# The second queue: every other 1 MB weight load of the FFN issued by ScalarE instead of SyncE

## The chip, the cores and the metric

The kernel runs on the 8 cores of one Trainium2 chip, cores 0 to 3 on one die and 4 to 7 on the other. The cores don't exchange data; each works on its own rows with its own copy of the weights. The time is device microseconds of the slowest core. Three runs of the kernel before gave 896.2, 896.66 and 897.72 us, median 896.66 us.

## The reference, cut to what matters

One inference step of one decoder layer, for a prompt of 256 tokens and 8 samples of 8 tokens. The mixer (a gated recurrence and differential attention, merged by gates) comes first, then the FFN:

```python
mixed = (sigmoid(g_hg) * y_hg + sigmoid(g_da) * y_da) @ w_out
x = x + rms_norm(mixed, norm_mix_post)
h = rms_norm(x, norm_ffn_pre)
gate, up = split(h @ w_ffn_up, 2)             # 2048 x 11264
ffn = (silu(gate) * up) @ w_ffn_down          # 5632 x 2048
x = x + rms_norm(ffn, norm_ffn_post)
```

All weights are float32. A core computes 40 rows (32 of the prompt, 8 of a sample), so in the FFN each weight is fetched once from memory (HBM) and used for few rows.

## The kernel before, in words

**The stream.** All weights are read in one order, STREAM (L85 to L100), in granules of 128 x 1024 float32, 512 KB each: the input projection woven with cache pages, then the branch projections hg0 to da1 (8 granules each), out0 and out1 (16 each), the FFN's up0 to up10 (16 each), down1 and down0 (44 each). From hg0 on, two neighbours of the stream are one load of 1 MB (pair_first, L125). The loads are counted: 176 is the first of hg0, 208 the first of up0, 224 the first of up2, 338 the last pair, and 339 and 340 are single granules of 512 KB. So up0 is loads 208 to 215, up1 216 to 223, down1 296 to 317, down0 318 to 340.

**The slots.** A load goes into slots in SBUF that it takes over from an earlier granule. From out0 on there are 34 slots, 17 pairs, so load n takes the slots of load n-17 (the table SLOT, L114, and PREVIOUS, L137).

**Who issues.** SyncE (SP) runs through the stream in order (L409 to L420): it waits until the slots are free (slot_free, L323; in this part `granule_used`, which TensorE counts up with each granule, L1130), until the load that used the same landing semaphore 20 loads ago has landed (L414), and issues: L418 for a pair, L420 for a single granule. GpSimd issues cache pages and small things on a queue of its own, none of them after x_rows at about 430 us.

**Who uses.** TensorE waits for a granule's landing (has_landed, L338) and multiplies it by the 64 columns of rows kept in SBUF: 4 matmuls of 512 columns in the profile's rows, L1128, 8 for a 1 MB load. Each up set s ends in a small chain: ScalarE waits for the set's last granule and takes a sigmoid (L739), VectorE makes act_rows (L1074, L1077), TensorE transposes these at granule 4 of the next set (turn_hidden, L1384), and ScalarE copies them to hid (hidden_in, L729). Set s+2 of the up sets may write its PSUM bank only after the chain of set s. Before up0, ScalarE runs the norm and, as its last piece, kept_gain(2) (L727), which TensorE serves at granule 8 of up0. After down0 there follow a square sum (L526), a sum over pairs (L1404), a root (L749), a reciprocal (L1085), the scaling (L1088) and the stores (L428).

Of the kernel before, what the change touches and what calls it, by code (L numbers as in the profile page):

```python
# [24 lines left out]
P = 128  # L25
# [38 lines left out]
SETS = {"K0": 8, "dq": 16, "K1": 8, "hq": 16, "F0": 8, "F1": 8, "hgate": 16, "V0": 8, "V1": 8, "ghg0": 16, "I0": 8, "ghg1": 16,  # L64
        "I1": 8, "gda0": 16, "gda1": 16, "hg0": 8, "hg1": 8, "da0": 8, "da1": 8, "out0": 16, "out1": 16}
# [19 lines left out]
STREAM = []  # L85
# [17 lines left out]
NUMBER = {item: n for n, item in enumerate(WEIGHTS)}  # L103
NUMBER.update({item: n for n, item in enumerate(PAGE_ITEMS)})
PLACE = {item: i for i, item in enumerate(STREAM)}
# [3 lines left out]
RING, WIDE, BUFS, EXTRA = 12, 6, 4, 8  # L109
PAIRS_FROM, PAIRS_TO = PLACE["w", "hg0", 0], len(STREAM) - 2  # L110
# [3 lines left out]
SLOT, _order, _at = [], list(range(RING)), 0  # L114
# [7 lines left out]
PAGE_SEMS, LANDINGS = 6, 20  # L122


def pair_first(i):  # L125

    return i - (i - PAIRS_FROM) % 2 if PAIRS_FROM <= i < PAIRS_TO else i


LOADS, _loads = {}, 0  # L130
for _i, _item in enumerate(STREAM):
    if _item[0] == "w":
        if pair_first(_i) == _i:
            _loads += 1
        LOADS[_item] = _loads - 1

PREVIOUS = []  # L137
# [11 lines left out]
def end_of(name):  # L149

    return NUMBER["w", name, SETS[name] - 1] + 1


def build(nc, w_stream, xT, x_pair, ck, cv, st, pt, g_pre, g_rows, hgw, lbl, lamv, table, c_ident, c_hot, c_pair,
          c_pick_s, c_pick_p, c_map, c_part, c_past, c_causal, c_rows, y, k_T, v_T, h_p, h_s):
    with ExitStack() as ctx:  # L156
# [5 lines left out]
        def sem(name):  # L162
            if name not in sems:
                sems[name] = ctx.enter_context(nc.semaphore(name))
            return sems[name]
# [88 lines left out]
        at_sq.close()  # L254
        at_tok = ExitStack()
        v_tok = [sb(f"v_tok{n}", [rows, HEADS * DV], F32, at_tok) for n, (_, rows) in zip("ABC", TOK)]
        i_tok = [sb(f"i_tok{n}", [rows, HEADS * DV], F32, at_tok) for n, (_, rows) in zip("ABC", TOK)]

        at_x = ExitStack()
# [17 lines left out]
        a_T = s_all[0:ROWS, KEYS - 512:KEYS]  # L277
        s_own = bias_p
        pT_own = [by_key[0:rows, 256 * n:256 * n + 256] for n, (_, rows) in enumerate(TOK)]
        at_s.close()  # L280
        at_tok.close()
# [8 lines left out]
        def two_slots(j):  # L290

            for more, count in ((raw_near, RING), (raw_wide, WIDE), (raw_split, 2 * BUFS), (raw_extra, EXTRA)):
                if j < count:
                    return more[:, j:j + 2, :].rearrange("p a n -> p (a n)")
                j -= count
# [19 lines left out]
        landed = [sem(f"landed{j}") for j in range(LANDINGS)]  # L315
# [7 lines left out]
        def slot_free(eng, i):  # L323

            before = PREVIOUS[i]
            if before is None:
                if SLOT[i] >= RING:
                    left = COLUMNS_LEFT if SLOT[i] < RING + WIDE else SPLIT_LEFT if SLOT[i] < RING + WIDE + 2 * BUFS else MIXER_LEFT
                    for name, n in left:
                        eng.wait_ge(sem(name), n)  # L330
                return
            item = STREAM[before]
            if item[0] == "w" and NUMBER[item] < SPLIT:
                eng.wait_ge(lo_ready, NUMBER[item] + 1)
            elif item[0] == "w":
                eng.wait_ge(used, NUMBER[item] + 1)  # L336
            else:
                eng.wait_ge(page_used, NUMBER[item] + 1)  # L338

        def has_landed(eng, item):  # L340
            i, n = PLACE[item], NUMBER[item]
            if item[0] == "w":
                n = LOADS[item]
                eng.wait_ge(landed[n % LANDINGS], 16 * (n // LANDINGS + 1))
            else:
                eng.wait_ge(page_landed[n % PAGE_SEMS], 16 * (n // PAGE_SEMS + 1))
            return raw[SLOT[i]]
# [52 lines left out]
        @block.sync  # L400
        def _(sp):
            sp.dma_start(g_cols[:, :], g_pre).then_inc(sem("gain_landed"), 16)
            def load_x(q):
                blocks = slice(*X_PARTS[q])
                sp.dma_start(x_raw[:, blocks, :], xT[:, blocks, :]).then_inc(sem(f"x_landed{q}"), 16)


            load_x(0)
            for i, item in enumerate(STREAM):  # L409
                if item[0] == "w" and pair_first(i) == i:  # L410
                    n, load = NUMBER[item], LOADS[item]
                    slot_free(sp, i)
                    if load >= LANDINGS:
                        sp.wait_ge(landed[load % LANDINGS], 16 * (load // LANDINGS))  # L414
                    if PAIRS_FROM <= i < PAIRS_TO:
                        slot_free(sp, i + 1)
                        two = bass.AP(w_stream.tensor, n * P * 1024, [[2048, P], [1, 2048]])
                        sp.dma_start(two_slots(SLOT[i]), two).then_inc(landed[load % LANDINGS], 16)  # L418
                    else:
                        sp.dma_start(raw[SLOT[i]][:, :], w_stream[n]).then_inc(landed[load % LANDINGS], 16)  # L420
                if i < len(X_PARTS) - 1:
                    load_x(i + 1)
            for n in range(2):
                sp.wait_ge(sem("y_ready"), n + 1)
                cols = slice(512 * n, 512 * n + 512)
                for b in range(2):
                    rows = slice(LO_AT * b, LO_AT * b + ROWS)
                    sp.dma_start(y[b][:, cols], mixed[rows, cols]).then_inc(sem("y_stored"), 16)  # L428
            sp.wait_ge(sem("y_stored"), 64)
# [65 lines left out]

        @block.scalar
        def _(act):
            def hi(n):
                item = WEIGHTS[n]
                slot = has_landed(act, item)  # L500
                if n >= BUFS:
                    act.wait_ge(used, n - BUFS + 1)
                act.activation(w_hi[n % BUFS][:, :], slot[:, :], ACT.Copy).then_inc(hi_ready, 1)  # L503

            split = Splitter(hi)
            links = [0]

# [17 lines left out]
            def square_sum(dst, src, to):  # L525
                return act.activation(dst, src, ACT.Square, accum_out=to)  # L526
# [202 lines left out]
            def hidden_in(s):  # L729
                act.wait_ge(sem("hid_T"), s + 1)  # L730
                copy(hid[:, 4 * s:4 * s + 4, 0:ROWS].rearrange("p (g k) t -> p g k t", g=2), halves_view(6 + s % 2, 2), "hid_in")

            for s in range(UP_SETS):
                act.wait_ge(used, end_of(f"up{s}"))
                if s:
                    act.wait_ge(sem("act_out"), s)
                else:
                    act.wait_ge(sem("x1_rs"), 1)
                act.activation(sig[0:PACK, :], ps[0:PACK, ROW_BANK[f"up{s}"], 0:256], ACT.Sigmoid,  # L739
                               scale=small2[0:PACK, 3:4]).then_inc(sem("up_sig"), 1)  # L740
                hidden_in(s)

            act.activation(small2[0:1, 7:8], eps_c[0:1, 0:1], ACT.Sqrt)
            for n, name in enumerate(("down1", "down0")):
                act.wait_ge(used, end_of(name))
                square_sum(junk2[0:PACK, 512 * n:512 * n + 512], ps[0:PACK, ROW_BANK[name], :], sums[0:PACK, 4 + n:5 + n]).then_inc(
                    sem("ffn_squared"), 1)
# [823 lines left out]
```

## Time and profile before

| what | value |
|---|---|
| three runs | 896.2 to 897.72 us, median 896.66 us |
| the profiled execution's own time | 902.9 us |
| its span, slowest core (5) | 901.1 us; the other cores 894.4 to 898.9 us |
| TensorE busy | 697.6 us, 77% of the span |
| ScalarE busy | 258.9 us, 29% |
| DMA of the hardware queue q1 | 266.76 MB, 89.4% of the 16 engines' span |
| read from HBM | 285.91 MB |
| 1 MB weight loads | 163, median 33.7 us from issue to landing |

Busy shares are averages over the span. The mixer (to about 480 us) keeps TensorE, VectorE and ScalarE busy; in the FFN (from about 490 us) VectorE and ScalarE have almost nothing to do. "DMA" is the mean busy share of the core's 16 DMA engines, "GB/s" what they moved.

### The profile page before, as it was taken

To read this page: it belongs to the slowest core of one execution; us is meant where nothing else is said; L and a number is where in the kernel's file an instruction comes from. 1 tells how busy PE (TensorE), PEld (TensorE's weight loads), DVE (VectorE), ACT (ScalarE), POOL (GpSimd) and SP (SyncE) were. 2 spreads that over 40 slices of the span, in tenths; PEclk is the share of its full clock that TensorE was granted. 3 is DMA by queue.
4 is the path that set the end of the run, shared out by engine and by line. 5 is a ranking of instruction groups with operands and counts; after the bars stand their busy time and mean duration, and the time that the engine had idled before them with its cause. 6 is when DMAs were issued, how large, how long until landed. Compare 5 with 4: busy or idle time off the path is not lost.

```text
span 901.1 us, 10472 instructions; the slowest of 8 cores (894.4 to 901.1 us)
## 1 busy us (share of the span) xinstructions
PE 697.6 (77%) x4284; PEld 401.4 (45%) x4284; DVE 307.4 (34%) x401; ACT 258.9 (29%) x340; POOL 66.8 (7%) x77
## 2 busy tenths in 40 slices
PE   5788899999999999868766866665667665666665
PEld 5768688888988887522212211111111111111111
DVE  5875877788777877411001000000000000000001
ACT  5764656555566677310001100000000000000000
POOL 0304001310020032300000000000000000000000
PEclk9899999999999999969998999999999999999999
DMA  8999999999989999999999999999999999999995
GB/s 247 273 337 281 333 305 296 310 333 321 336 277 314 337 306 330 297 343 330 332 339 339 343 328 339 340 334 331 343 341 331 335 343 339 333 339 340 339 332 193
DMA packets 57336, 289.20 MB, mean 321 GB/s; under 512 B 7489, under 2 KB 7585, under 8 KB 36422
## 3 DMA queue, kind: packets, MB, share of 16 engines
q1 hardware_dynamic: 50168, 266.76, 89.4%
q0 software_dynamic: 7120, 21.77, 7.9%
q8 instruction: 34, 0.56, 0.2%
q14 instruction: 14, 0.11, 0.0%
HBM read 285.91 MB, written 2.57 MB: 320 GB/s over the span
## 4 chain that ended last, share of the span: by engine, by line
DMA 53%; PE 1%; issue 0%; SPq 0%; ACT 0%; DVE 0%; DVEq 0%
DMA raw<-w_stream 51%; DMA h_s<-s 2%; PE ps L1128 1%; SPq L418 0%; DVE mixed L1088 0%; ACT junk L526 0%; DVEq L156 0%; PE ps L1404 0%; ACT small L749 0%; DVE small L1085 0%; SPq L330 0%; SPq L336 0%
## 5 line engine op out<-in xcount | busy, mean ns | idle before, releaser
L1128 PE MATMUL ps<-raw,in_b 128*64 128x512 f32 x832 | 205.2, 623 | 93.9 <-DMA raw<-w_stream 92.3
L756 DVE TENSOR_TENSOR w_lo<-raw,w_hi 128x1024 fp32r<-128x1024 f32 x176 | 209.1, 1221 | 86.2 <-ACT w_hi L503 85.5
L503 ACT ACTIVATE w_hi<-raw 128x1024 fp32r<-128x1024 f32 x176 | 179.1, 1053 | 119.6 <-PE ps L1113 87.7
L1128 PEld LDWEIGHTS ps<-raw,in_b 128*64 128x64 f32 x832 | 54.7, 140 | 233.6 <-DMA raw<-w_stream 142.0
L1113 PE MATMUL ps<-x_hi,w_hi 128*128 128x264 f32 x512 | 134.5, 297 | 16.9 <-ACT w_hi L503 15.8
L1113 PE MATMUL ps<-x_lo,w_hi 128*128 128x264 f32 x512 | 131.1, 290 | 0.0
L1128 PE MATMUL ps<-raw,hid 128*64 128x512 f32 x352 | 85.0, 603 | 49.9 <-DMA raw<-w_stream 49.5
L1113 PEld LDWEIGHTS ps<-x_hi,w_hi 128*128 128x128 f32 x512 | 99.1, 194 | 24.6 <-ACT w_hi L503 17.6
L1113 PEld LDWEIGHTS ps<-x_lo,w_hi 128*128 128x128 f32 x512 | 99.5, 194 | 1.2
L1074 DVE SCALAR_TENSOR_TENSOR gu<-ps,small,sig 104x256 f32<-104x256 f32 x11 | 5.3, 484 | 259.3 <-ACT sig L739 259.3
L1118 PE MATMUL ps<-w_lo,pack_a 128*104 128x512 f32 x224 | 70.8, 397 | 5.5 <-DVE w_lo L756 5.4
L1113 PE MATMUL ps<-x_hi,w_lo 128*128 128x264 f32 x512 | 74.2, 288 | 0.0
L1118 PE MATMUL ps<-w_hi,pack_a 128*104 128x512 f32 x224 | 72.0, 402 | 1.5 <-DVE lo_t L774 1.3
L1128 PEld LDWEIGHTS ps<-raw,hid 128*64 128x64 f32 x352 | 23.4, 136 | 110.8 <-issue 66.4
L1113 PEld LDWEIGHTS ps<-x_hi,w_lo 128*128 128x128 f32 x512 | 68.2, 193 | 0.0
L739 ACT ACTIVATE sig<-ps,small 104x256 f32<-104x256 f32 x11 | 5.2, 476 | 191.0 <-PE ps L1128 191.0
L526 ACT ACTIVATE junk<-ps 128x128 f32<-128x128 f32 (+1 forms) x12 | 4.5, 382 | 168.1 <-PE ps L1128 147.2
L1082 DVE TENSOR_TENSOR x1w<-ps,w_rows 104x512 f32<-104x512 f32 x2 | 1.4, 692 | 133.8 <-ACT junk L526 133.8
L1118 PEld LDWEIGHTS ps<-w_lo,pack_a 128*104 128x104 f32 x224 | 37.0, 168 | 22.3 <-DVE w_lo L756 9.0
L1128 PE MATMUL ps<-raw,in_a 128*64 128x512 f32 x128 | 31.0, 605 | 14.8 <-DMA raw<-w_stream 14.8
L1118 PEld LDWEIGHTS ps<-w_hi,pack_a 128*104 128x104 f32 x224 | 33.8, 169 | 10.1 <-ACT w_hi L503 2.2
L484 POOL DMA_INDIRECT raw<-cv,page_at x16 | 22.1, 1378 | 80.7 <-DVE w_lo L756 59.8
(260 smaller groups left out, 366.5 us busy)
## 6 DMA issues: line engine op xcount, KB each, us to landing
raw<-w_stream SPq DMA_DIRECT2D x163, 1024.0 KB, 33.7
raw<-w_stream SPq DMA_DIRECT2D x178, 512.0 KB, 10.6
x_raw<-xT SPq DMA_DIRECT2D x3, 528.0 KB, 13.0
bias_rows<-bias_vec POOLq DMA_DIRECT2D x1, 848.0 KB, 11.7
x_raw<-xT SPq DMA_DIRECT2D x2, 264.0 KB, 6.7
s<-st POOLq DMA_DIRECT2D x1, 512.0 KB, 17.7
h_p<-s_in POOLq DMA_DIRECT2D x1, 512.0 KB, 10.9
h_s<-s POOLq DMA_DIRECT2D x1, 512.0 KB, 14.4
```

The source lines that it names most:

```text
L484: pool.indirect_dma_start(raw[SLOT[i]][:, :], None, ck if item[0] == "k" else cv, bass.IndirectOffsetOnAxis(ap=page_at[:, item[2]:item[2] ...
L503: act.activation(w_hi[n % BUFS][:, :], slot[:, :], ACT.Copy).then_inc(hi_ready, 1)
L526: return act.activation(dst, src, ACT.Square, accum_out=to)
L739: act.activation(sig[0:PACK, :], ps[0:PACK, ROW_BANK[f"up{s}"], 0:256], ACT.Sigmoid, scale=small2[0:PACK, 3:4]).then_inc(sem("up_sig"), 1)
L756: dve.tensor_tensor(w_lo[n % BUFS][:, :], raw[SLOT[PLACE[WEIGHTS[n]]]][:, :], w_hi[n % BUFS][:, :].bitcast(F32), ALU.subtract).then_inc(lo ...
L1074: chain(dve.scalar_tensor_tensor(gu[0:PACK, :], bank[:, 0:256], small2[0:PACK, 4:5], sig[0:PACK, :], ALU.mult, ALU.mult))
L1082: done(dve.tensor_tensor(x1w[0:PACK, cols], ps[0:PACK, ROW_BANK[name], :], w_rows[0:PACK, 2, cols], ALU.mult), "ffn_out")
L1113: mm = pe.matmul(ps[:, m, 0:T], w[:, c, m, :], x[:, 2 * q + c, :], start=first, stop=last)
L1118: mm = pe.matmul(ps[0:PACK, 4 + b, :], pack_a[:, q, :], w[:, 512 * b:512 * b + 512], start=q == 0 and w is hi_w, stop=q == SETS[name] - 1 ...
L1128: mm = pe.matmul(ps[LO_AT * b:LO_AT * b + WIDE_X, ROW_BANK[name], :], x[:, k0 + q, :], slot[:, 512 * b:512 * b + 512], start=q == 0, stop= ...
```

## The change

A load of the stream is now issued by ScalarE when by_act says so: from ACT_FROM on (granule 2 of up2, load 225) to the last pair, every other pair, which are the odd loads 225, 227, ... 337, 57 of them. SyncE skips these and issues the even ones and the two single granules. ScalarE issues them in loads_before(name), which it calls ahead of its wait for the end of each up set and of down1 and down0. The call issues those of its loads whose slots are freed within that set, each after the same waits as before. In each of the 11 up sets these are four, freed by granules 1, 5, 9 and 13, in down1 eleven and in down0 two.

```diff
+ACT_FROM = PLACE["w", "up0", 0] + RING + WIDE + 2 * BUFS + EXTRA
+
+def by_act(i):
+
+    return ACT_FROM <= i < PAIRS_TO and pair_first(i) == i and (i - PAIRS_FROM) % 4 == 2
...
             for i, item in enumerate(STREAM):
-                if item[0] == "w" and pair_first(i) == i:
+                if item[0] == "w" and pair_first(i) == i and not by_act(i):
                     n, load = NUMBER[item], LOADS[item]
                     slot_free(sp, i)
...
         def _(act):
+            def loads_before(name):
+
+                for i in range(PLACE["w", "up0", 0], len(STREAM)):
+                    if by_act(i) and PLACE["w", name, 0] <= PREVIOUS[i + 1] < PLACE["w", name, 0] + SETS[name]:
+                        n, load = NUMBER[STREAM[i]], LOADS[STREAM[i]]
+                        slot_free(act, i)
+                        slot_free(act, i + 1)
+                        act.wait_ge(landed[load % LANDINGS], 16 * (load // LANDINGS))
+                        two = bass.AP(w_stream.tensor, n * P * 1024, [[2048, P], [1, 2048]])
+                        act.dma_start(two_slots(SLOT[i]), two).then_inc(landed[load % LANDINGS], 16)
+
...
             for s in range(UP_SETS):
+                loads_before(f"up{s}")
                 act.wait_ge(used, end_of(f"up{s}"))
...
             for n, name in enumerate(("down1", "down0")):
+                loads_before(name)
                 act.wait_ge(used, end_of(name))
```

On SyncE, the end of the stream before (raw<-w_stream is a weight load, 128x2048 a pair, y<-mixed the output):

```order
L420 DMA raw<-w_stream 128x1024 x172
L418 DMA raw<-w_stream 128x2048 x163
L420 DMA raw<-w_stream 128x1024 x2
L428 DMA y<-mixed 40x512 x4
L156 UNCONDITIONAL_BRANCH
```

and now:

```order
L428 DMA raw<-w_stream 128x1024 x172
L426 DMA raw<-w_stream 128x2048 x106
L428 DMA raw<-w_stream 128x1024 x2
L436 DMA y<-mixed 40x512 x4
L164 UNCONDITIONAL_BRANCH
```

57 of the 163 pairs are gone from SyncE; its two single granules remain last. On ScalarE, from the last piece of the norm (w_rows, kept_gain(2)) through the first two up sets, before:

```order
L725 ACTIVATE small<-ps,eps_c 104x1
L514 ACTIVATE w_rows<-ps 104x1024
L739 ACT_TABLE_LOAD
L739 ACTIVATE sig<-ps,small 104x256
L514 ACTIVATE hid<-ps 128x4x40
L739 ACTIVATE sig<-ps,small 104x256
L514 ACTIVATE hid<-ps 128x4x40
```

and now:

```order
L744 ACTIVATE small<-ps,eps_c 104x1
L533 ACTIVATE w_rows<-ps 104x1024
L515 DMA raw<-w_stream 128x2048 x4
L759 ACT_TABLE_LOAD
L759 ACTIVATE sig<-ps,small 104x256
L533 ACTIVATE hid<-ps 128x4x40
L515 DMA raw<-w_stream 128x2048 x4
L759 ACTIVATE sig<-ps,small 104x256
L533 ACTIVATE hid<-ps 128x4x40
```

Four loads now stand between the copy to hid (which needs TensorE's transposes at granule 4) and the sigmoid of the set. At the end of ScalarE's program now, from the last set's copy on:

```order
L533 ACTIVATE hid<-ps 128x4x40
L763 ACT_TABLE_LOAD
L763 ACTIVATE small<-eps_c 1x1
L515 DMA raw<-w_stream 128x2048 x11
L545 ACTIVATE junk,sums<-ps 104x512
L515 DMA raw<-w_stream 128x2048 x2
L545 ACTIVATE junk,sums<-ps 104x512
L770 ACTIVATE small<-ps,eps_c 104x1
```

Eleven loads stand ahead of the square sum of down1 and two ahead of that of down0; before, the two square sums followed each other. The instructions of TensorE, VectorE and GpSimd are the same in the same order.

## Rows read from the trace of the kernel before

**Rows 1.** Spans of the cores and granted clock, the slowest core.

```profile
core 5: 901.1 us, clock 0.976
```

**Rows 2.** Page, part 2: busy tenths in 40 slices of 22.5 us; GB/s.

```profile
PEclk9899999999999999969998999999999999999999
DMA  8999999999989999999999999999999999999995
GB/s 247 273 337 281 333 305 296 310 333 321 336 277 314 337 306 330 297 343 330 332 339 339 343 328 339 340 334 331 343 341 331 335 343 339 333 339 340 339 332 193
```

**Rows 3.** Busy time by stretch, core 5; last three columns: clock, DMA share, GB/s.

```profile
core 5: us, PE busy (x) PEld busy (x) DVE busy (x) ACT busy (x) POOL busy (x), PEclk, DMA share, GB/s
503.00:509.00 6.00, 5.91 (x28) 1.72 (x24) 0.00 (x0) 1.30 (x2) 0.00 (x0) 1.00 1.00 347
509.00:889.00 380.00, 241.36 (x992) 64.57 (x994) 10.64 (x23) 10.73 (x26) 0.00 (x0) 0.99 1.00 337
```

**Rows 4.** The chain that ended last, from 503 us on, shares of the stretch by line.

```profile
by line: DMA raw<-w_stream 100.9%; PE ps L1128 2.5%; issue 0.2%; DVE mixed L1088 0.2%; ACT junk L526 0.2%; DVEq L156 0.2%; SPq L418 0.2%; PE ps L1404 0.1%; ACT small L749 0.1%; DVE small L1085 0.0%; SPq L336 0.0%
```

**Rows 5.** Line L418, SyncE's 1 MB loads: duration ns min/median/max, time to landing.

```profile
L418 SPq DMA_DIRECT2D raw<-w_stream x163: 327/2508/9029, 362.2 to 857.7; - x163
...
DMA to landing us min/median/max: 6.5/33.7/38.3
```

**Rows 6.** Line L418 again, in the window 362 to 503.5 us.

```profile
L418 SPq DMA_DIRECT2D raw<-w_stream x50: 327/652/8272, 362.2 to 503.3; - x50
```

**Rows 7.** Waits from 503 to 891 us: total us, times, longest.

```profile
PEld ps L1128 <- DMA raw<-w_stream: 178.6, 92, 3.2
```

**Rows 8.** ScalarE in order of time: start us, us, operation, idle before.

```profile
501.93 1.02 ACT L514 ACTIVATE w_rows<-ps 104x1024 f32<-104x1024 f32 x1 [10.82 <-PE ps L1419]
...
508.95 0.48 ACT L739 ACTIVATE sig<-ps,small 104x256 f32<-104x256 f32 x1 [4.70 <-PE ps L1128]
...
609.08 0.47 ACT L739 ACTIVATE sig<-ps,small 104x256 f32<-104x256 f32 x1 [18.51 <-PE ps L1128]
615.76 0.31 ACT L514 ACTIVATE hid<-ps 128x160 f32<-128x160 f32 x1 [6.20 <-PE ps L1389]
635.59 0.48 ACT L739 ACTIVATE sig<-ps,small 104x256 f32<-104x256 f32 x1 [19.53 <-PE ps L1128]
```

**Rows 9.** TensorE in order of time, early and mid FFN.

```profile
490.76 9.24 PE L1128 MATMUL ps<-raw,in_b 128*64 128x512 f32 x32
...
501.82 7.09 PE L1128 MATMUL ps<-raw,in_b 128*64 128x512 f32 x32
...
613.46 1.94 PE L1128 MATMUL ps<-raw,in_b 128*64 128x512 f32 x8 [0.92 <-DMA raw<-w_stream]
615.32 0.40 PE L1389 MATMUL ps<-ident,act_rows 104*128 104x104 f32 x2
```

**Rows 10.** DMA queues from 408 to 415 us: packets, MB, share of 16 engines.

```profile
DMA packets 399, 2.28 MB, mean 325 GB/s; under 512 B 45, under 2 KB 45, under 8 KB 197
...
q1 hardware_dynamic: 231, 1.65, 76.7%
q0 software_dynamic: 168, 0.62, 21.7%
```

**Rows 11.** DMA from 550 to 850 us, GB/s in 40 slices of 7.5 us.

```profile
GB/s 344 346 341 334 347 333 346 310 353 324 323 351 341 340 341 350 323 343 328 329 343 341 317 352 340 343 339 341 333 346 331 323 343 345 329 342 340 339 341 342
DMA packets 13912, 101.37 MB, mean 338 GB/s; under 512 B 1545, under 2 KB 1545, under 8 KB 1545
```

**Rows 12.** The end in order of time, TensorE, then VectorE and SyncE.

```profile
888.60 1.94 PE L1128 MATMUL ps<-raw,hid 128*64 128x512 f32 x8 [0.50 <-DMA raw<-w_stream]
...
891.14 3.65 PE L1128 MATMUL ps<-raw,hid 128*64 128x512 f32 x16 [0.61 <-DMA raw<-w_stream]
...
893.56 0.35 PEld L1128 LDWEIGHTS ps<-raw,hid 128*64 128x64 f32 x4 [0.51 <-DMA raw<-w_stream]
...
896.63 1.42 DVE L1088 SCALAR_TENSOR_TENSOR mixed<-x1w,small,mixed 104x512 f32<-104x512 f32 x2
```

## The prediction

> **What bounds the kernel now.** I read the granted clock and the spans first: core 5 is the slowest, its clock is near full [rows 1]. Then the page's part 2: from the middle of the span on, the DMA digit is 9 in every slice but the last and the rate stands at 328 to 343 GB/s, where it was uneven before [rows 2]. By stretch, the FFN from 509 to 889 us has a DMA share of 1.00 at 337 GB/s, while TensorE is busy 241.36 of 380 us [rows 3]. The chain of waits says the same in another way: of the time from 503 us on, weight loads hold 100.9% of the stretch's length (a share can pass 100% because the first one began earlier), everything else together under 4% [rows 4]. So in the whole part that the change touches the end is set by bytes through the DMA engines and by what little is left to do once the last bytes are in. Two numbers of pace are needed below. A load: the sigmoids at 508.95 and 635.59 us are five sets apart, 40 loads, (635.59 - 508.95)/40 = 3.17 us for each 1 MB [rows 8]. TensorE's part of it: 16 matmuls back to back take 3.65 us, 8 take 1.94 us, so a further load costs 1.71 us at full clock [rows 12]. It idles 3.17 - 1.71 = 1.46 us per load, waiting for landings [rows 7].
>
> A load is 33.7 us from issue to landing, that is 33.7/3.17 = 10.6 loads in flight, though 17 pairs of slots exist. SyncE's issues last 2.5 us at the median, against 327 ns at least [rows 5]: it sits in the issuing instruction until the queue takes more. That looks like a bottleneck and is none, since the engines behind it are at share 1.00.
>
> **The change part by part.** *Removed:* 57 issues from SyncE. Those cost it some 57 x 2.5 = 143 us of blocked time. All of it lies beside engines that are full; worth 0. The bytes are the same: 0.
>
> *Added on ScalarE:* 57 issues with their waits. The trace has no issue on ScalarE; by SyncE's, one takes between 0.33 and 9.03 us, 2.5 at the median [rows 5]. ScalarE has 18.51 us idle ahead of a sigmoid and 6.20 ahead of the copy to hid [rows 8]. The last of a set's four loads is freed by granule 13, two granules before the set's end, so a blocked issue of 2.5 us ends about when the sigmoid is due; one of 9.03 us would make it late by 9.03 - 1.71 = 7.3 us. Behind it wait VectorE's act_rows and TensorE's transposes. They run at 615.32 us [rows 9], the sigmoid at 609.08; with 0.47 us for it and about 1 us of VectorE the slack is some 4.7 us. Bounds for one set are so 0 and 7.3 - 4.7 = 2.6 us, and even these fall on a TensorE that waits 1.46 us per load anyway. I take 0, by the median.
>
> *Moved: the order in which bytes arrive.* One queue delivers in the order of the stream. Two queues don't, and this is the only term I put a price on. Where GpSimd's queue and SyncE's had work together, they had 168 and 231 packets through in 7 us [rows 10], nearly one for one; the packets of SyncE's pairs are 8 KB on either queue, so I let two queues with work get half the bytes each. The Trainium skill says so too (DMA: Bandwidth & Descriptors, "Queues, rings and completion order": each DMA engine takes turns between the queues that have work, packet by packet). Were the order kept across queues instead, this term would be 0.
>
> At 503.3 us SyncE issues its 50th pair, load 225 [rows 6], and TensorE is in load 212 (granule 8 of up0 began at 501.82 [rows 9]); the 10.6 loads ahead of it in flight are 214 to 224. ScalarE is done with w_rows at 501.93 + 1.02 = 502.95 us [rows 8] and finds the slots of 225 and 227 free, those of 229 and 231 within 4 us. These take every second packet while TensorE needs 214. Until TensorE is through with 223, ScalarE issues eight loads (four in up0, four in up1), and all but one or two land among SyncE's eleven. So at load 224 TensorE is later than before by 6 or 7 x 3.17 = 19 to 22 us, and has as many odd loads lying ready in their slots. No byte is lost by it: SyncE's queue is never empty, the engines stay full. From there on each queue gets one slot for two loads used, and the lead stays. What nibbles at it: the load freed by granule 1 of a set is issued only behind the copy to hid, after granule 4, some 5 us late. When that empties ScalarE's queue for a moment, SyncE's gets the whole rate and the lead shrinks. That ends where ScalarE's queue holds two loads at most, a lead of 6. TensorE now gets its work in twos: 3.42 us busy, 2.9 idle; before, its weight loads waited up to 3.2 us at a clock of 0.99 to 1.00 [rows 3, 7], so I expect no fall of the clock.
>
> *The end.* The lead must be worked off. Take as zero the time at which load 320 is used, which frees ScalarE's last load 337. SyncE has 322 to 338 and the two halves to deliver (10 loads' worth, of which 1.71/6.34 = 0.3 is in), ScalarE two (1.9 left). At half the rate (6.34 us each) 322 lands at 4.5 and 324 at 10.8 us; ScalarE is through at 12; then SyncE has the full rate, 326 at 14.6, 328 at 17.8, and so on to 336 at 30.5, 338 at 33.6, the halves at 35.2 and 36.8. TensorE needs 3.42 us for an even load and the odd one that lies ready, and one such pair becomes possible every 3.17 us. From 14.6 on it is the slower one: 326 to 337 are 12 x 1.71 = 20.5, done at 35.1; 338 at 36.8, the halves at 37.7 and 38.5. Without the lead the end is the last landing and half a load, 36.8 + 0.9 = 37.7. The difference is 0.8 us; with a lead of 5 or 8 I get about 0.3 or 1.3. TensorE at 1.2 GHz in these 24 us would cost far more; but it goes from gaps of 2.9 us into steady work. The only slow stretch of the FFN (32 matmuls in 9.24 us against 7.09 [rows 9]) came behind the norm, where it had hardly worked.
>
> *Sum:* 0 + 0 + 0.8. The profiled execution took 902.9 us, 6.2 more than the median of the three runs; it becomes 903.7. By the same difference the median 896.66 becomes **897.4 us**. Under 0.2% (1.8 us) this measurement can hardly tell from no change.
>
> **The rivals.**
> *A, the rate rises with two queues.* For it: a load of SyncE's keeps the queue at its limit (2.5 us blocked), the slots of six loads were unused, and the rate isn't at a hard stop: slices of 7.5 us reach 354 GB/s [rows 11] and 503 to 509 us had 347 [rows 3]. Against it: the share is already 1.00 with one queue, slices swing to both sides, and no row says that queue depth makes them. At 354 the 380 us would shrink by 380 x (1 - 337/354) = 18 us, the outer bound; one per cent, which I find plausible, gives -3.8 + 0.8, 893.7 us. The Trainium skill (same page, "Specifications") puts the HBM limit per core at about 358 GB/s; by that the stretch could shrink by an estimated 22 us. Its section "Issuing engines are not separate DMA queues" speaks against this rival: issuing from several engines saves only the time of issuing. Chance 0.20.
> *B, the rate falls.* The engines turn between two places in memory, packet by packet. For it: the 7 us with both queues at work had 325 GB/s [rows 10], the long mean is 338 [rows 11]. Against: those packets were mostly 4 KB ones, a single slice of one queue went down to 310. At 325 all through it would be 380 x (337/325 - 1) = 14 us, the outer bound; one per cent is 3.8 + 0.8, 901.3 us. This side decides early: with 0.8 us from the end, 1.0 us more crosses the 0.2%, a rate lower by 0.3%, below 336. Chance 0.22.
> *C, ScalarE's queue falls behind instead of leading,* because its issues are held up behind SyncE's full queue or get less than half. Then TensorE waits for odd loads, SyncE's lie ready, and the last to land is 337 with 337, 338 and two halves still to multiply: 3 x 1.71 = 5.1 us behind the last landing instead of 0.9, so +4.2, 900.9 us. For it: issues that block 2.5 us and ScalarE's late first load of each set. Against: from up2 on SyncE's queue holds 9 loads at most, under the 10.6 at which it blocked. Chance 0.08.
> *D, nothing changes at all,* not even the end (order kept, or the lead eaten up): 896.7 us. Chance 0.07.
>
> **How the numbers follow.** My forecast has 0.43 and by itself 896.9 to 898.2 us. Within 0.2%: 0.43 + 0.07 = 0.50. Faster: 0.20. Slower: 0.22 + 0.08 = 0.30. The range takes in A and B at one to one and a half per cent less or more than now, but not their outer bounds: 892.3 to 902.8 us.
>
> **What would show it.** Two hardware queues under DMA, the second with 57 x 1.05 = 60 MB. The rate from 509 us on at 337 with share 1.00 (A: 340 or more, B: under 336). The first ScalarE loads land some 25 us after issue, SyncE's last before them take over 50. Sigmoids of up1 and up2 about 20 us later than before, then every 25.4 us. In mid FFN, 16 matmuls in a row with a wait for a landing after each; at the end a run of over 100 matmuls without one. If instead the gaps stand ahead of odd loads, it was C. Wrong in kind would be a DMA share below 0.98 in mid FFN, or sets that end on a wait for act_rows or hid.

## The result, and the profile after

The changed kernel took 898.97 us at the median of 12 runs, the kernel before, timed beside it in 12 runs, 896.99 us. The ratio is 1.0024 with a 95% interval of 1.0015 to 1.0033: 2.2 us slower, small but clear of noise. The likeliest case of the prediction was 0.8 us, too little to be told from no change; the time lies in the range, on the side that had a chance of 0.30. In some executions, on two of the three chips of the experiments in most of them, the cores of one die ran slower at a lower granted clock, whatever the kernel; the ratios, and the differences over cores 0 to 3 given further down, leave out what was disturbed by it.

The profiled run of the changed kernel took 898.15 us and that of the kernel before 902.9 us. Single runs differ by more than the effect, so its size comes from the ratio, and the profiles only say where time goes.

The page of the changed kernel, part 2 (answers to [rows 2]), the queues and the issues, slowest core 1, span 896.4 us:

```profile
PEclk9999999999999999969998866999999998989999
DMA  8999999999989999999999999999999999999993
GB/s 258 297 319 312 326 334 295 324 333 325 322 270 326 340 295 322 311 341 329 339 340 345 340 332 342 342 343 333 339 343 341 332 341 343 341 330 344 340 343 134
...
q1 hardware_dynamic: 41960, 206.99, 70.4%
q10 hardware_dynamic: 8208, 59.77, 18.7%
...
raw<-w_stream SPq DMA_DIRECT2D x106, 1024.0 KB, 48.5
...
raw<-w_stream ACTq DMA_DIRECT2D x57, 1024.0 KB, 21.7
```

The 57 loads went through a second hardware queue, q10, 60 MB. They land 21.7 us after issue at the median, SyncE's 48.5 us (33.7 before [rows 5]). At the median an issue is short on both engines (duration ns min/median/max; SyncE's median was 2508 before [rows 5]):

```profile
L426 SPq DMA_DIRECT2D raw<-w_stream x106: 327/328/16381, 356.9 to 848.9; - x106
...
L515 ACTq DMA_DIRECT2D raw<-w_stream x57: 334/334/571, 496.1 to 847.2; - x57
```

The DMA digits of the FFN are 9 as before. The clock is new: 8, 6 and 6 tenths in slices 23 to 25, and an 8 in two later ones.

TensorE's first loads after ScalarE's first issue, and ScalarE itself, changed kernel, core 1, in order of time (start us, us, operation, idle before):

```profile
501.94 1.94 PE L1149 MATMUL ps<-raw,in_b 128*64 128x512 f32 x8 [0.61 <-DMA raw<-w_stream]
507.95 2.69 PE L1149 MATMUL ps<-raw,in_b 128*64 128x512 f32 x8 [4.07 <-DMA raw<-w_stream]
514.33 3.68 PE L1149 MATMUL ps<-raw,in_b 128*64 128x512 f32 x8 [3.68 <-DMA raw<-w_stream]
...
496.14 5.60 ACTq L515 DMA_DIRECT2D raw<-w_stream  x4
...
503.92 0.47 ACT L759 ACTIVATE sig<-ps,small 104x256 f32<-104x256 f32 x1 [0.81 <-PE ps L1149]
518.59 0.30 ACT L533 ACTIVATE hid<-ps 128x160 f32<-128x160 f32 x1 [14.19 <-PE ps L1410]
518.67 28.56 ACTq L515 DMA_DIRECT2D raw<-w_stream  x4
551.36 0.47 ACT L759 ACTIVATE sig<-ps,small 104x256 f32<-104x256 f32 x1 [32.47 <-PE ps L1149]
```

After 501.94 a load arrives every 6.0 to 6.4 us, twice the 3.17 us of before: the other half of the bytes are ScalarE's. The sigmoids of up0 and up1 are 551.36 - 503.92 = 47.4 us apart. On the same core of the kernel before they were 25.6 us apart (501.43 and 527.03), so TensorE falls back by some 22 us. Mid FFN and the end, changed kernel, core 1, TensorE:

```profile
595.60 3.65 PE L1149 MATMUL ps<-raw,in_b 128*64 128x512 f32 x16 [0.60 <-DMA raw<-w_stream]
...
601.53 3.65 PE L1149 MATMUL ps<-raw,in_b 128*64 128x512 f32 x16 [1.96 <-DMA raw<-w_stream]
607.54 5.35 PE L1149 MATMUL ps<-raw,in_b 128*64 128x512 f32 x16 [2.36 <-DMA raw<-w_stream]
...
863.37 3.65 PE L1149 MATMUL ps<-raw,hid 128*64 128x512 f32 x16 [1.35 <-DMA raw<-w_stream]
869.24 20.82 PE L1149 MATMUL ps<-raw,hid 128*64 128x512 f32 x96 [2.21 <-DMA raw<-w_stream]
```

Work comes in twos, 16 matmuls after each landing, where it was 8 [rows 9]. At the end there are 96 matmuls without a wait, where there were 16 [rows 12]. The DMA engines in these last microseconds, by stretch (last columns clock, DMA share, GB/s), changed kernel:

```profile
870.00:880.00 10.00, 10.00 (x49) 3.98 (x47) 0.00 (x0) 0.00 (x0) 0.00 (x0) 1.00 0.98 337
880.00:882.00 2.00, 2.00 (x12) 0.86 (x10) 0.00 (x0) 0.00 (x0) 0.00 (x0) 1.00 0.53 213
882.00:884.00 2.00, 2.00 (x12) 0.84 (x10) 0.00 (x0) 0.00 (x0) 0.00 (x0) 1.00 0.21 86
884.00:886.00 2.00, 2.00 (x13) 0.72 (x10) 0.00 (x0) 0.00 (x0) 0.00 (x0) 1.00 0.11 41
886.00:888.00 2.00, 2.00 (x12) 0.86 (x10) 0.00 (x0) 0.00 (x0) 0.00 (x0) 1.00 0.00 0
888.00:890.00 2.00, 2.00 (x10) 0.52 (x6) 0.00 (x0) 0.00 (x0) 0.00 (x0) 1.00 0.00 0
```

and in the kernel before, core 5, where TensorE ended at 894.8:

```profile
890.00:892.00 2.00, 1.39 (x8) 0.40 (x6) 0.00 (x0) 0.00 (x0) 0.00 (x0) 1.00 0.21 84
892.00:894.00 2.00, 2.00 (x12) 0.83 (x10) 0.00 (x0) 0.00 (x0) 0.00 (x0) 1.00 0.04 14
894.00:896.00 2.00, 1.22 (x8) 0.43 (x4) 0.45 (x1) 0.69 (x2) 0.00 (x0) 1.00 0.00 0
```

Bytes still come in until 886.1 us in the changed kernel; TensorE is busy at clock 1.00 in every stretch and ends at 890.1. Before, the last byte came at 893.1 and TensorE ended at 894.8. By the records of the packets, over the eight cores: TensorE ends 1.6 us after the last byte before (all cores alike), 3.5 to 4.1 us after it with the change, 3.8 at the mean. I call this the tail. It grew by 2.2 us.

The rate from 560 to 840 us had grown too, and on all eight cores. Core 0 of before, then of the changed kernel:

```profile
DMA packets 12998, 94.71 MB, mean 338 GB/s; under 512 B 1443, under 2 KB 1443, under 8 KB 1443
```

```profile
DMA packets 13050, 95.13 MB, mean 340 GB/s; under 512 B 1444, under 2 KB 1444, under 8 KB 1444
```

So there were two readings. **T:** the end costs more than the growth of the tail says, some 4 us, and the second queue's higher rate gives 2 us back. **T2,** formed after the first four runs: the tail is the whole cost and the rate differs by run. The rival **R:** the tail is harmless, and issuing from ScalarE or the lower clock costs something all through the FFN.

### The profile page after: what moved, and what is told of

It reads as the page before. It is cut to its first block, busy times and chain, and to the rows that moved or that the text cites. A ratio compares the mean times of both kernels' runs of the same rounds, so it can differ in the third digit from the quotient of the medians.

```text
span 896.4 us, 10472 instructions; the slowest of 8 cores (888.9 to 896.4 us)
## 1 busy us (share of the span) xinstructions
PE 716.2 (80%) x4284; PEld 417.8 (47%) x4284; DVE 307.3 (34%) x401; ACT 258.5 (29%) x340; POOL 66.7 (7%) x77
## 4 chain that ended last, share of the span: by engine, by line
DMA 30%; PE 17%; another core or an unknown queue 6%; SPq 1%; issue 0%; ACT 0%; DVE 0%; DVEq 0%
DMA raw<-w_stream 28%; PE ps L1149 17%; DMA h_s<-s 2%; SPq L426 1%; PE ps L1410 0%; DVE mixed L1109 0%; ACT junk L545 0%; DVEq L164 0%; PE ps L1425 0%; ACT small L770 0%; DVE small L1106 0%; SPq L338 0%; SPq L344 0%
## 5 line engine op out<-in xcount | busy, mean ns | idle before, releaser
L1149 PE MATMUL ps<-raw,in_b 128*64 128x512 f32 x832 | 224.1, 689 | 88.3 <-DMA raw<-w_stream 88.3
L1149 PEld LDWEIGHTS ps<-raw,in_b 128*64 128x64 f32 x832 | 64.6, 154 | 235.5 <-issue 129.1
L1149 PE MATMUL ps<-raw,hid 128*64 128x512 f32 x352 | 86.1, 638 | 36.8 <-DMA raw<-w_stream 36.8
L1149 PEld LDWEIGHTS ps<-raw,hid 128*64 128x64 f32 x352 | 30.3, 145 | 91.9 <-issue 91.9
L1139 PEld LDWEIGHTS ps<-w_hi,pack_a 128*104 128x104 f32 x224 | 33.7, 168 | 7.7 <-issue 1.6
## 6 DMA issues: line engine op xcount, KB each, us to landing
raw<-w_stream SPq DMA_DIRECT2D x106, 1024.0 KB, 48.5
raw<-w_stream ACTq DMA_DIRECT2D x57, 1024.0 KB, 21.7
```

What stands on the lines that cost most here:

```text
L1139: mm = pe.matmul(ps[0:PACK, 4 + b, :], pack_a[:, q, :], w[:, 512 * b:512 * b + 512], start=q == 0 and w is hi_w, stop=q == SETS[name] - 1 ...
L1149: mm = pe.matmul(ps[LO_AT * b:LO_AT * b + WIDE_X, ROW_BANK[name], :], x[:, k0 + q, :], slot[:, 512 * b:512 * b + 512], start=q == 0, stop= ...
```

## The experiments

Beside the ratio I give the difference of the mean span of cores 0 to 3 to the same of the kernel before on the same chip, with its 95% interval. "Tail" is the mean over cores 0 to 3 in the profiled run.

**1. The second queue without the end.** In by_act, `i < PAIRS_TO` becomes

```diff
-    return ACT_FROM <= i < PAIRS_TO and ...
+    return ACT_FROM <= i < PLACE["w", "down1", 0] and ...
```

> ScalarE issues its odd loads only up to 295, the last odd one ahead of down1; from 296 on SyncE issues all. Theory T (the loss is the end, where TensorE works off the lead of the odd loads, some 4 us; against it two queues move 340 instead of 338 GB/s, about 1.9 us over the FFN): the lead is gone before the end, 4/5 of the rate's gain stays, so about 1.5 us faster than before, ratio 0.998 to 0.999, and the last matmuls are 16 in a row as before. Rival R (the loss is spread over the FFN: issuing from ScalarE, or TensorE's lower clock): four fifths of the 2 us remain, ratio 1.0015 to 1.002.

Ratio 0.9992 (0.9973 to 1.0011), cores 0 to 3: -0.4 +- 0.9 us, tail 1.6. The end of core 0:

```profile
881.42 1.94 PE L1149 MATMUL ps<-raw,hid 128*64 128x512 f32 x8 [0.43 <-DMA raw<-w_stream]
883.95 3.65 PE L1149 MATMUL ps<-raw,hid 128*64 128x512 f32 x16 [0.59 <-DMA raw<-w_stream]
```

Eight, then 16 matmuls, each after a wait for bytes, as before the change [rows 12]. From 550 to 720 us this kernel still had two queues and a clock of 0.92. With the tail the cost is gone, though the second queue carried 36 of its 57 loads. The gain of 1.5 us that T asked for does not show: it lies just outside the interval of cores 0 to 3 and inside that of the ratio.

**2. The end alone.**

```diff
-    return ACT_FROM <= i < PAIRS_TO and ...
+    return PLACE["w", "down1", 0] <= i < PAIRS_TO and ...
```

> The other part alone: ScalarE issues odd loads only from 297 on (down1 and down0), 21 of them. T: the lead is built within down1 and the whole cost of the end stays, with a fifth of the rate's gain: 2.5 to 3.5 us slower than before, ratio 1.003 to 1.004. R: a fifth of 2 us, ratio 1.0005 or less.

Ratio 1.0029 (1.0006 to 1.0053), +3.0 +- 1.1 us, tail 4.0; core 0:

```profile
859.45 9.93 PE L1149 MATMUL ps<-raw,hid 128*64 128x512 f32 x32 [3.30 <-DMA raw<-w_stream]
869.77 21.01 PE L1149 MATMUL ps<-raw,hid 128*64 128x512 f32 x96 [0.40 <-DMA raw<-w_stream]
```

21 loads on the second queue cost as much as 57. R asked for a fifth of the 2 us; a cost spread over the FFN is excluded. The clock by stretch on the same core is full while there is one queue and lower once the second has joined it:

```profile
550.00:700.00 150.00, 93.86 (x394) 24.72 (x392) 5.43 (x12) 4.66 (x12) 0.00 (x0) 1.00 1.00 340
750.00:850.00 100.00, 68.23 (x254) 21.81 (x256) 1.59 (x3) 3.25 (x7) 0.00 (x0) 0.87 1.00 339
```

The first of these lines also speaks against T: 340 GB/s with one queue. (A second queue isn't the only thing that goes with a low clock; see number 7.)

**3. Half the lead.** In loads_before each load is issued when TensorE is 16 granules further:

```diff
+LATER = 16
...
-  ... PLACE["w", name, 0] <= PREVIOUS[i + 1] < PLACE["w", name, 0] + SETS[name]:
+  ... PLACE["w", name, 0] <= PREVIOUS[i + 1] + LATER < PLACE["w", name, 0] + SETS[name]:
...
+                        act.wait_ge(used, NUMBER[STREAM[PREVIOUS[i + 1] + LATER]] + 1)
```

> As the changed kernel, but ScalarE issues each of its loads 16 granules (8 loads) of TensorE's progress later, so that at most four odd loads are out or ready instead of eight. T: a lead of 2 or 3 instead of 6, a run of some 40 to 60 matmuls at the end instead of 96 to 112, most of the cost gone: 0.5 us faster to 0.5 us slower than before, ratio 0.9995 to 1.0005. R: 2 us slower as the changed kernel, 1.002.

The lead halved: 32 to 48 matmuls in the last run, a tail of 2.7 us. The time did not come down by as much: 1.0033 (1.0013 to 1.0054), +2.5 +- 1.1 us, where the tail explains 1.1 (2.7 - 1.6). Both intervals end just above that, at 1.2 and 1.4 us, and the ratio that was expected, at most 1.0005, is missed. I don't know whether the rest is chance or a cost of its own; open.

**4. Half of TensorE's work at the end, first try.** In down0, granules 2 to 41, the matmuls of the second 512 columns are left out:

```diff
-                    for b in range(2):
+                    for b in range(1 if name == "down0" and 2 <= q < 42 else 2):
```

> The changed kernel with the second half (the two matmuls for the second 512 columns) of granules 2 to 41 of down0 left out, so half of TensorE's work in the last set but for its ends; all loads stay. T: TensorE keeps up with SyncE's landings and the end falls to the last landing: 3.5 to 4.5 us faster than the changed kernel, 1.5 to 2.5 us faster than before, ratio 0.997 to 0.9985. R: no more than 0.5 us off the changed kernel, ratio 1.0015 to 1.0025.

1.0029 (1.0008 to 1.0051), +3.5 +- 0.9 us, tail 4.5: as the changed kernel, which by its expectation was R's result. The profile of core 0 shows why it isn't evidence:

```profile
865.46 20.78 PE L1149 MATMUL ps<-raw,hid 128*64 128x512 f32 x52 [1.64 <-DMA raw<-w_stream]
```

52 matmuls in 20.78 us, 0.40 us each, where 96 took 20.82, 0.22 each. The two halves b write different rows of PSUM (0 to 63 and 64 to 127) and run beside each other: in the changed kernel's core 0 they start 0.04 us apart and a pair follows every 0.43 us; here the single ones start every 0.43 us too. The experiment hadn't lightened TensorE at all.

**5. The two kernels again, side by side.** No edit.

> The kernel before, unchanged, for a profile and core spans beside the next ones. If the 340 GB/s of the changed kernel is owed to two queues, this one shows 337 to 338 GB/s in mid FFN again and 359 us from 120 MB left to the last byte; if the rate differs by run or place, it may as well show 339 or 340. The last bytes end 1.6 us ahead of TensorE in either case.

> The changed kernel, unchanged, on the same chip as the other runs. Theory T2 (the end alone costs: TensorE ends 3.8 us after the last byte instead of 1.6, and the rate is not touched by the change): mean over the cores 2 to 2.5 us over the kernel before, ratio 1.002 to 1.003. Theory T (the end costs over 3 us, a higher rate gives 2 us back): a rate of 340 GB/s against 338 again, same ratio.

The kernel before had 339.7 to 340.7 GB/s on cores 0 to 3 from 560 to 840 us; its core 0:

```profile
DMA packets 13052, 95.11 MB, mean 340 GB/s; under 512 B 1448, under 2 KB 1448, under 8 KB 1448
```

The changed kernel had 338.2 to 338.6 there this time; its core 0:

```profile
DMA packets 12987, 94.71 MB, mean 338 GB/s; under 512 B 1432, under 2 KB 1432, under 8 KB 1432
```

The order of the two is turned round: the rate is a matter of the run, and T falls. There is no ratio for this chip. On cores 0 to 3 the kernel before differed from its own reference runs by -0.6 +- 0.9 us, the changed one by +2.9 +- 1.3 us, with a tail of 4.6 us.

**6. Half of TensorE's work at the end, second try.** Both halves kept, over 256 instead of 512 columns in the same granules:

```diff
+                        wide = 256 if name == "down0" and 2 <= q < 42 else 512
-  mm = pe.matmul(ps[..., ROW_BANK[name], :], x[:, k0 + q, :], slot[:, 512 * b:512 * b + 512],
+  mm = pe.matmul(ps[..., ROW_BANK[name], 0:wide], x[:, k0 + q, :], slot[:, 512 * b:512 * b + wide],
```

> The changed kernel with the matmuls of granules 2 to 41 of down0 over 256 instead of 512 columns, both halves kept: the rest of down0's product in these granules is left out, all loads stay. The earlier cut dropped one of two matmuls that run beside each other, and its matmuls then began 0.43 us apart instead of 0.21, so TensorE was no faster. Here a load should take it about 0.9 us at full clock. T2 and T: TensorE is never behind at the end, it ends at most 1.6 us after the last byte, and the time is that of the kernel before or up to 1 us less, 2 to 3 us faster than the changed kernel. R (the cost is spread over the FFN): within 0.5 us of the changed kernel.

> The changed kernel with 256 instead of 512 columns in granules 2 to 41 of down0 (the rest of down0's product in them is left out), again, for its ratio beside the changed kernel's. T2: 0.999 to 1.0005, 2 us or more under the changed kernel. R: within 0.5 us of the changed kernel.

All loads in the same order on the same queues; only the work behind them is smaller:

```profile
879.16 1.95 PE L1150 MATMUL ps<-raw,hid 128*64 128x256 f32 x16 [0.92 <-DMA raw<-w_stream]
882.26 2.30 PE L1150 MATMUL ps<-raw,hid 128*64 128x256 f32 x12 [1.15 <-DMA raw<-w_stream]
885.54 1.08 PE L1150 MATMUL ps<-raw,hid 128*64 128x512 f32 x4 [0.98 <-DMA raw<-w_stream]
```

Sixteen matmuls now take 1.95 us and each group waits for bytes. Tail 1.5 us in both runs. First chip: +0.7 +- 1.2 us on cores 0 to 3. Second: +0.5 +- 0.8 us, ratio 1.0005 (0.998 to 1.003), 2.9 us under the changed kernel beside it (number 8). This is the direct test: take away TensorE's work behind the last bytes and the cost goes with it. (The smaller work also frees slots sooner, but on the first chip the last byte did not come sooner for it: at 887.3 us at the mean of cores 0 to 3, against 886.3 in number 5's profile of the changed kernel.)

**7. ScalarE issues everything from load 225 on.** by_act without the test for every other pair, and with the two single granules:

```diff
-    return ACT_FROM <= i < PAIRS_TO and pair_first(i) == i and (i - PAIRS_FROM) % 4 == 2
+    return ACT_FROM <= i and STREAM[i][0] == "w" and pair_first(i) == i
```

> ScalarE issues every load from 225 on, SyncE none. There is again one queue in the order of the stream once SyncE's backlog has landed. T2 and T: no lead at the end, 16 matmuls in a row there, clock near 1.00, ratio 0.9995 to 1.0005 though ScalarE issues twice as many loads and may block in them. R (issuing from ScalarE costs): 2 us slower or more, ratio 1.002 to 1.004, with sigmoids or copies to hid that TensorE waits for.

> ScalarE issues every load from 225 on, as measured once on a chip with one disturbed die, where the undisturbed cores were 0.2 us over the kernel before with an uncertainty of 0.7. T2: ratio 0.9995 to 1.0005. If ScalarE's issues cost: over 1.001.

First chip +0.2 +- 1.6 us, second +0.2 +- 1.1 us, ratio 1.0006 (0.9982 to 1.003), tail 1.6 both times. Core 0 of the second run, ScalarE's issues (duration ns min/median/max) and a piece of the FFN:

```profile
L519 ACTq DMA_DIRECT2D raw<-w_stream x114: 334/2480/8305, 492.9 to 843.1; - x114
...
620.33 22.34 ACTq L519 DMA_DIRECT2D raw<-w_stream  x8
642.77 0.47 ACT L763 ACTIVATE sig<-ps,small 104x256 f32<-104x256 f32 x1 [22.22 <-issue]
...
619.60 0.61 PE L1414 MATMUL ps<-ident,act_rows 104*128 104x104 f32 x2 [8.80 <-DVE act_rows L1102]
620.14 16.78 PE L1153 MATMUL ps<-raw,in_b 128*64 128x512 f32 x64
```

This kernel had what the prediction feared of ScalarE: issues that block 2.5 us, sigmoids late behind them, TensorE waiting 7 to 10 us for act_rows in eight of the sets, and a clock at least as low, with one queue:

```profile
509.00:880.00 371.00, 251.25 (x992) 75.12 (x994) 9.73 (x21) 10.24 (x25) 0.00 (x0) 0.86 1.00 338
```

And none of it cost time that these runs can tell: the engines moved bytes at a share of 1.00 meanwhile, TensorE caught up 64 matmuls in a row, and it was level again before the end. With one queue for all loads from 225 on, the end was as before, whoever issued.

**8. The changed kernel a third time, and SyncE back from down0.**

> The changed kernel, unchanged, as the measure for the three runs beside it. T2 (TensorE's work behind the last bytes is the whole cost): it ends about 4 us after the last byte, 2 to 3 us slower than before, ratio 1.002 to 1.0035.

> ScalarE issues odd loads up to 317, the last of down1, SyncE all of down0. T2: the lead is worked off within the first loads of down0, while bytes still flow; TensorE ends 1.6 us after the last byte with 16 matmuls in a row, ratio 0.9995 to 1.0005, although the clock stays low through the 93 loads of two queues. If the low clock or the issues on ScalarE cost (R): 1.5 us slower or more, ratio over 1.0015.

The changed kernel: 1.0034 (1.0014 to 1.0055), +3.4 +- 1.0 us, tail 3.9. With ScalarE's loads ending at 317 (`i < PLACE["w", "down0", 0]`) the tail is 1.6 us on all eight cores; the ratio is too wide to use (1.0042, 0.9993 to 1.0092), cores 0 to 3 say +1.4 +- 0.9 us. That is 2 us under the changed kernel, yet a little over what I expected.

Together, cores 0 to 3:

| kernels | tail, us | difference to before, us |
|---|---|---|
| tail kept: changed kernel (twice), 2, 4 | 3.9 to 4.6 | +2.9, +3.4, +3.0, +3.5 |
| half lead: 3 | 2.7 | +2.5 |
| tail gone: 1, 6 (twice), 7 (twice), 8 | 1.5 to 1.6 | -0.4, +0.7, +0.5, +0.2, +0.2, +1.4 |

The groups' means are 3.2 and 0.4 us, 2.8 apart; their tails are 4.2 and 1.6 us, 2.6 apart. So T2 accounts for the main part. It may not be all: numbers 3 and 8 each lie 1.4 us above what their tails explain, just outside their intervals, and all eleven differences together lie 0.6 us above what their tails explain at the mean (several share the same runs of the kernel before). Whether this rest is a cost, and of what, is open. No version was shown to beat the kernel before.

## Why the prediction was right or wrong

**What bounds it:** right. Share 1.00 and the same bytes; removing 143 us of blocked issues on SyncE gained nothing.

**ScalarE's issues at 0:** right in the sum, not in the duration. They took 0.33 us each (at most 0.57), not the 2.5 us taken from SyncE. Number 7 showed them blocking for 2.5 us, and no cost of it could be told either.

**Half the bytes for each queue, the transition, the lead:** right. 6.0 to 6.4 us per load after the take-over, some 22 us of delay at up2 against 19 to 22, pairs of 16 matmuls, a last run of 96 or 112 matmuls, four cores each, against 112.

**The end:** the step that was mis-sized. I reckoned 0.8 us, measured were 2.2 in the tail of the first profile, 2.3 to 3.0 in the later ones. The mechanism is the one described; the term used 3.17 us between landings up to the last. But landings come closer at the end, and the trace of before had it. TensorE's loads there, core 5:

```profile
870.83 1.94 PE L1128 MATMUL ps<-raw,hid 128*64 128x512 f32 x8 [1.00 <-DMA raw<-w_stream]
873.54 1.94 PE L1128 MATMUL ps<-raw,hid 128*64 128x512 f32 x8 [0.77 <-DMA raw<-w_stream]
```

From 870.83 to the start at 891.14 [rows 12] are seven loads: 20.31/7 = 2.90 us each. The other cores of that profile had 2.94 to 3.12 us, all eight 3.01 at the mean. TensorE needs 3.42 us for a pair of loads. Against 3.17 it loses 0.25 us with each pair, against 2.90 it loses 0.52, twice as much. With 2.90 the working of the prediction gives, from the landing of 326 on, 336 at 14.5 us, 338 at 17.4, the halves at 18.9 and 20.3; TensorE's 14 loads take 24.1 us; a tail of 3.8 us, where the last half load alone would be 1.1 by the same reckoning. That is 2.7 us; with 3.01 it is 1.9. The runs show 2.2 to 3.0. The changed kernel shows the same term directly. The prediction had the last byte 36.8 - 14.6 = 22.2 us after the start of the last run of 112 matmuls; on the four cores that had 112 it came after 20.5 to 20.8 us. On core 0 they began at 861.14 and took 24.25 us, the last byte came 20.8 us after their start:

```profile
861.14 24.25 PE L1149 MATMUL ps<-raw,hid 128*64 128x512 f32 x112 [0.85 <-DMA raw<-w_stream]
```

These 1.4 us are what is missing between 0.8 and 2.2. The place where the measurement was said to tell a loss from no change is 1.8 us, so this one number, an average used where its end value was wanted, decided between the forecast and what came.

**No fall of the clock:** wrong. It was granted at 0.89 from 509 to 880 us instead of 0.99 (core 1 after, against [rows 3]). It was lowest in the transition, 0.69 from 500 to 550 us, where waits of up to 4.1 us stood between loads. Later some waits of 1.9 to 2.6 us between pairs were followed by stretches at 1.2 GHz (16 matmuls in 5.35 us instead of 3.65), others of 2.7 and 3.3 us were not; before, waits of up to 3.2 us between smaller portions had left the clock at 0.99. No run shows a cost of it in the middle. In the last run of matmuls most cores were at full clock (20.8 us for 96 matmuls); a few were not:

```profile
868.00 25.66 PE L1149 MATMUL ps<-raw,hid 128*64 128x512 f32 x112 [2.61 <-DMA raw<-w_stream]
```

This is core 3 of the changed kernel's second profile, 25.7 us for 112 instead of 24.25, and its tail was 5.8 us. So the clock explains part of why the later tails were longer.

**Rivals:** A and B (rate up or down) are out, since the rate swapped sides between two runs. C, ScalarE's queue behind, is out: the waits stand ahead of pairs, and SyncE's loads are the ones in flight for 48.5 us. The time came out on B's and C's side, but by the mechanism of the forecast, with a larger term.

## What to carry to other kernels

Here a second DMA queue added no bytes per second to engines whose share was 1.00 already (338 and 340 GB/s came both with one queue and with two); it changed the order of arrival. The queue that joined while the other had a backlog took half the rate at once (a load of the first queue every 6.0 to 6.4 us instead of 3.17), its bytes lay ready early, and the consumer paid that back at the end, since its 3.42 us for two loads is more than the 2.9 to 3.2 us in which one arrives. If two queues are wanted for another reason, let one queue have the last stretch alone, from a point before the last slots are filled: numbers 1 and 8 brought the tail back to 1.6 us in this way. And price an end with the pace of the end.

## What the runs showed of the hardware that was not expected

- Two 128x512 float32 matmuls of 64 columns each, into PSUM rows 0 to 63 and 64 to 127, started 0.04 us apart, and the next two 0.43 us after them; with one of the two left out, the single ones also started 0.43 us apart. What halved this work was 256 instead of 512 columns streamed (16 matmuls in 1.95 us instead of 3.65), not fewer matmuls.
- With about 10.6 loads of 1 MB in flight (33.7/3.17) an issue held SyncE for 2.5 us at the median, up to 9.0; in the changed kernel, with about 7.7 in flight (48.5/6.34), for 0.33 us at the median. ScalarE with all loads (number 7) showed the same as SyncE before: 0.33, 2.48 and 8.3 us.
- The granted clock fell to 0.87 to 0.92 where TensorE got the same work in portions of 3.65 us instead of 1.94 us, with waits of mostly 2 to 3 us between them, and to 0.86 in number 7, where a wait of 8.8 us stood ahead of 64 matmuls in a row.
- The same kernel moved 338 GB/s in one profiled run and 340 on another chip. Half a percent of rate, here 2 us, is no evidence from a single profile, even if all eight cores show it.
